# Splitting a depthwise convolution of 31 taps among four engines: six or four taps go to ScalarE and GpSimd

### What is the reference?

```python
def _causal_dwconv(x_hist, w, b):            # w: 31 taps per channel
    y = lax.conv_general_dilated(x_hist, w[:, None, :], window_strides=(1,), padding='VALID',
        dimension_numbers=('NWC', 'WIO', 'NWC'), feature_group_count=w.shape[-1])
    return y + b

def _conv_module(h, hist, w_pw1, b_pw1, w_dw, b_dw, ln_g, ln_b, w_pw2, b_pw2):
    a = h @ w_pw1 + b_pw1                                         # 1024 -> 2048
    glu = a[..., :D_MODEL] * jax.nn.sigmoid(a[..., D_MODEL:])
    full = jnp.concatenate([hist, glu], axis=1)                   # 30 rows of history
    c = jax.nn.silu(_layernorm(_causal_dwconv(full, w_dw, b_dw), ln_g, ln_b))
    return c @ w_pw2 + b_pw2, full[:, -(CONV_WIDTH - 1):]
```

### What does the change do?

ScalarE multiplies the first six taps of tiles 0 to 6 (four of tile 7) into a ring of four buffers, PROD. GpSimd adds these products up in ACCP, and also masks the halo of each GLU tile. VectorE then adds eight more taps (none for tile 7), beginning from ACCP, in an accumulator that now lies in a PSUM bank. TensorE keeps 9 of 16 steps for tiles 0 to 6 and 14 for tile 7; the tap matrices shrink with them. On ScalarE the first four products of a tile stand ahead of the copying of the previous tile's columns out of PSUM, the last two behind it. The mean of the first tile (M0) is added once by VectorE for tile 1, and by GpSimd from tile 2 on.

```diff
-DVE_STEPS = [5] * (KT - 1) + [0]
-PE_STEPS = [range(n, STEPS) for n in DVE_STEPS]
+POOL_TAPS = [6] * (KT - 1) + [4]
+DVE_TAPS = [8] * (KT - 1) + [0]
+SIDE_STEPS = [(p + d) // PHASES for p, d in zip(POOL_TAPS, DVE_TAPS)]
+PE_STEPS = [range(n, STEPS) for n in SIDE_STEPS]
+ADDS = [n - (m < 2) for m, n in enumerate(POOL_TAPS)]
+PRODUCTS = 4
...
+        ACC = PS[:, ACC_BANK, 0:LAST - HIST]
...
+        def product_added(n):
+
+            m = max(m for m in range(KT) if sum(POOL_TAPS[:m]) <= n)
+            k = n - sum(POOL_TAPS[:m])
+            return s_accp, sum(ADDS[:m]) + max(k + (m >= 2), 1)
...
+            def products(m, first, end):
+
+                for k in range(first, min(end, POOL_TAPS[m])):
+                    n = sum(POOL_TAPS[:m]) + k
+                    if n >= PRODUCTS:
+                        act.wait_ge(*product_added(n - PRODUCTS))
+                    F_(PROD[:, n % PRODUCTS, :], GLU[:, m, k:k + LAST - HIST], ACT.Copy, scale=par(PTAP + m * CW + k)).then_inc(s_prod, 1)
...
                 phases(m)
+                products(m, 0, PRODUCTS)
                 if m == 0:
                     split_hi(U_PW1 + AHEAD)
                 if m >= 1:
...
                     conv_columns(m - 1, 1)
                 if m in (1, 2):
                     split_hi(U_PW1 + m + AHEAD)
+                products(m, PRODUCTS, CW)
...
             def taps_of(m, first=0, end=None):
 
-                for k in range(PHASES * DVE_STEPS[m])[first:end]:
-                    src, tap = GLU[:, m, k:k + LAST - HIST], par(PTAP + m * CW + k)
+                dve.wait_ge(s_glu, m + 1)
+                for k in range(DVE_TAPS[m])[first:end]:
+                    at = POOL_TAPS[m] + k
+                    src, tap = GLU[:, m, at:at + LAST - HIST], par(PTAP + m * CW + at)
                     if k >= 1:
                         dve.wait_ge(s_acc, taps_done[0])
...
+                        added = ACC
                     else:
...
+                        dve.wait_ge(s_accp, sum(ADDS[:m + 1]))
+                        added = ACCP[:, :]
+                    v.scalar_tensor_tensor(ACC, src, tap, added, ALU.mult, ALU.add).then_inc(s_acc, 1)
                     taps_done[0] += 1
...
-                dve.wait_ge(s_glu0, m + 1)
-                v.tensor_tensor(GLU[:, m, 0:HALO], GLU[:, m, 0:HALO], MASK[:, 0:HALO], ALU.mult).then_inc(s_glu, 1)
                 if m == 0:
                     tail_begun()
                     taps_of(0, end=EARLY_TAPS)
...
+            def glu_masked(m):
+
+                pool.wait_ge(s_glu0, m + 1)
+                g.tensor_tensor(GLU[:, m, 0:HALO], GLU[:, m, 0:HALO], MASK[:, 0:HALO], ALU.mult).then_inc(s_glu, 1)
...
+            def add_products(m):
+
+                first = sum(POOL_TAPS[:m])
+                if m >= 1:
+                    pool.wait_ge(s_acc, DVE_TAPS_BY[m - 1] + 1)
+                for i in range(ADDS[m]):
+                    n = first + i + (m < 2)
+                    pool.wait_ge(s_prod, n + 1)
...
+                    g.tensor_tensor(ACCP[:, :], other, PROD[:, n % PRODUCTS, :], ALU.add).then_inc(s_accp, 1)
+                    added[0] += 1
+
+            pool.wait_ge(s_mask_halo, 16)
+            for m in range(KT):
+                glu_masked(m)
+                add_products(m)
```

More of the change, by code:

```diff
@@ L92 @@
 STEPS = (CW + 1) // PHASES
-DVE_STEPS = [5] * (KT - 1) + [0]
-PE_STEPS = [range(n, STEPS) for n in DVE_STEPS]
+POOL_TAPS = [6] * (KT - 1) + [4]
+DVE_TAPS = [8] * (KT - 1) + [0]
+SIDE_STEPS = [(p + d) // PHASES for p, d in zip(POOL_TAPS, DVE_TAPS)]
+PE_STEPS = [range(n, STEPS) for n in SIDE_STEPS]
+DVE_TAPS_BY = [sum(DVE_TAPS[:m]) + (m >= 2) for m in range(KT)]
+ADDS = [n - (m < 2) for m, n in enumerate(POOL_TAPS)]
+PRODUCTS = 4
 TAPW = max(len(r) for r in PE_STEPS) * P
@@ L147 @@
 TURNED = [(88, [0, 88, N0 - 88]), (N3 // 2, [0, N3 // 2])]
+ACC_BANK = 5
 MEAN_BANK, SQUARE_BANK, MU_BANK, RSTD_BANK, IDLE_BANK = 0, 5, 3, 5, 6
@@ L200, in build @@
             TAIL = sb("TAIL", [P, KT, NX - LAST], F32, s)
-            ACC = sb("ACC", [P, LAST - HIST], F32, s)
+            ACCP = sb("ACCP", [P, LAST - HIST], F32, s)
+            PROD = sb("PROD", [P, PRODUCTS, LAST - HIST], F32, s)
             SUMC = sb("SUMC", [P, N0], F32, s)
@@ L455, in build @@
         s_acc = sem("conv_dve_tap_added")
+        s_prod = sem("conv_tap_product_ready")
+        s_accp = sem("conv_tap_product_added")
         s_conv = sem("conv_taken")
@@ L943, in taps_of, with mean_of_first_added @@
             def taps_of(m, first=0, end=None):
-                for k in range(PHASES * DVE_STEPS[m])[first:end]:
-                    src, tap = GLU[:, m, k:k + LAST - HIST], par(PTAP + m * CW + k)
+                dve.wait_ge(s_glu, m + 1)
+                for k in range(DVE_TAPS[m])[first:end]:
+                    at = POOL_TAPS[m] + k
+                    src, tap = GLU[:, m, at:at + LAST - HIST], par(PTAP + m * CW + at)
                     if k >= 1:
                         dve.wait_ge(s_acc, taps_done[0])
-                    if k == 0 and m == 0:
-                        v.tensor_scalar(ACC[:, :], src, tap, None, ALU.mult).then_inc(s_acc, 1)
-                    else:
-                        v.scalar_tensor_tensor(ACC[:, :], src, tap, ACC[:, :] if k else M0[:, 0:LAST - HIST],
-                                               ALU.mult, ALU.add).then_inc(s_acc, 1)
+                        added = ACC
+                    else:
+                        dve.wait_ge(s_accp, sum(ADDS[:m + 1]))
+                        added = ACCP[:, :]
+                    v.scalar_tensor_tensor(ACC, src, tap, added, ALU.mult, ALU.add).then_inc(s_acc, 1)
                     taps_done[0] += 1
+            def mean_of_first_added():
+                dve.wait_ge(s_acc, taps_done[0])
+                v.tensor_tensor(ACC, ACC, M0[:, 0:LAST - HIST], ALU.add).then_inc(s_acc, 1)
+                taps_done[0] += 1
             def take_conv(m):
@@ L959, in take_conv @@
                                        TAIL[:, m, :], ALU.mult, ALU.add)
-                added = ACC if DVE_STEPS[m] else M0
-                dve.wait_ge(s_acc, taps_done[0])
+                if DVE_TAPS[m]:
+                    added = ACC
+                    dve.wait_ge(s_acc, taps_done[0])
+                else:
+                    added = ACCP[:, :]
+                    dve.wait_ge(s_accp, sum(ADDS[:m + 1]))
                 if m == KT - 1:
@@ L973, in take_conv @@
                     dve.wait_ge(s_rest, m + 1)
-                    v.tensor_tensor(CONV[:, m, 0:LAST - HIST], CONV[:, m, 0:LAST - HIST], added[:, 0:LAST - HIST], ALU.add).then_inc(s_conv, 1)
+                    v.tensor_tensor(CONV[:, m, 0:LAST - HIST], CONV[:, m, 0:LAST - HIST], added, ALU.add).then_inc(s_conv, 1)
             def first_mean_taken():
@@ L1023, in _ @@
                     taps_of(m - 1, EARLY_TAPS if m == 1 else 0)
+                    if m == 2:
+                        mean_of_first_added()
                     take_conv(m - 1)
@@ L1032, in _ @@
             v.tensor_copy(HS[:, :, HIST:CW], GLU[:, :, NX - 1:NX]).then_inc(s_cout, 1)
-            taps_of(KT - 1)
             split_lo(U_PW2 + AHEAD - 1, 0)
@@ L1381, in add_squares @@
                                     ALU.add).then_inc(s_sqa, 1)
+            def glu_masked(m):
+                pool.wait_ge(s_glu0, m + 1)
+                g.tensor_tensor(GLU[:, m, 0:HALO], GLU[:, m, 0:HALO], MASK[:, 0:HALO], ALU.mult).then_inc(s_glu, 1)
+            added = [0]
+            def add_products(m):
[5 more added lines that the diff above has]
+                    pool.wait_ge(s_prod, n + 1)
+                    if i >= 1:
+                        pool.wait_ge(s_accp, added[0])
+                        other = ACCP[:, :]
+                    elif m >= 2:
+                        pool.wait_ge(s_m0, 1)
+                        other = M0[:, 0:LAST - HIST]
+                    else:
+                        other = PROD[:, first % PRODUCTS, :]
+                    g.tensor_tensor(ACCP[:, :], other, PROD[:, n % PRODUCTS, :], ALU.add).then_inc(s_accp, 1)
[4 more added lines that the diff above has]
+                add_products(m)
             pool.wait_ge(s_mu, 1)
@@ L1991, in tap_matrices @@
     taps[1:CW + 1] = w
-    for m, n in enumerate(DVE_STEPS):
+    for m, n in enumerate(SIDE_STEPS):
         taps[0:PHASES * n + 1, m * P:(m + 1) * P] = 0
```

### What does the profiler show before the change?

The page is one execution under the profiler, slowest core; times in us unless marked ns, Lnnn a source line. Parts: engine busy times, 40 slices in busy tenths (PEclk is TensorE's granted clock), DMA queues, the critical chain, the costliest instruction groups (busy, mean ns, idle before and its releaser), DMA issues.

```text
span 510.9 us, 11477 instructions; the slowest of 8 cores (506.4 to 510.9 us)
## 1 busy us (share of the span) xinstructions
PE 499.5 (98%) x4280; PEld 469.7 (92%) x4280; DVE 385.3 (75%) x793; ACT 320.9 (63%) x705; POOL 139.8 (27%) x238
## 2 busy tenths in 40 slices
PE   8999999999999999999999999999999999999996
PEld 6899999989999999999999999998789999999895
DVE  3989899979978887776674865457867788886894
ACT  5665455555568887676764542512667886777873
POOL 0000000020325564444450110222332455555021
PEclk9999999979999999999999999999999999999998
DMA  8999977930975674555665452285983949999961
GB/s 209 290 297 286 292 230 239 304 119 0 190 161 196 219 246 174 203 203 196 237 240 205 158 189 98 60 256 174 215 232 113 302 153 290 325 336 316 334 240 42
DMA packets 21153, 109.41 MB, mean 214 GB/s; under 512 B 3586, under 2 KB 6658, under 8 KB 10986
## 3 DMA queue, kind: packets, MB, share of 16 engines
q1 hardware_dynamic: 21098, 108.68, 68.2%
HBM read 107.23 MB, written 1.45 MB: 213 GB/s over the span
## 4 chain that ended last, share of the span: by engine, by line
PE 58%; DVE 16%; issue 11%; POOL 6%; DMA 4%; ACT 2%; SPq 1%; DVEq 0%; POOLq 0%; ACTq 0%
PE PS L1476 14%; PE PS L1478 13%; PE PS L1492 13%; DVE ACC L952 5%; DMA RAW<-in_w_pw 4%; PE PS L1504 4%; DVE LO L878 3%; POOL SL L1398 3%; PE PS L1740 3%; PE PS L1826 2%; PE PS L1553 2%; PE PS L1515 2%; POOL T L1409 2%; PE PS L1775 1%; POOL GK L1407 1%
## 5 line engine op out<-in xcount | busy, mean ns | idle before, releaser
L878 DVE TENSOR_TENSOR LO<-RAW,HI 128x1024 bf16<-128x1024 f32 (+1 forms) x115 | 150.6, 1329 | 11.2 <-ACT HI L626 11.0
L626 ACT ACTIVATE HI<-RAW 128x1024 fp32r<-128x1024 f32 (+1 forms) x113 | 125.0, 1127 | 26.1 <-PE PS L1492 12.5
L1476 PE MATMUL PS<-HP,HI 128*128 128x260 f32 (+2 forms) x464 | 122.7, 297 | 0.0
L1478 PE MATMUL PS<-HP,HI 128*128 128x260 f32 (+2 forms) x464 | 117.5, 287 | 0.0
L1476 PEld LDWEIGHTS PS<-HP,HI 128*128 128x128 f32 x464 | 87.5, 189 | 1.1 <-DVE MF L1157 0.3
L1478 PEld LDWEIGHTS PS<-HP,HI 128*128 128x128 f32 x464 | 87.4, 188 | 0.1
L1398 POOL TENSOR_TENSOR SL<-SL,RS 128x260 f32<-128x260 f32 (+1 forms) x44 | 53.2, 1209 | 63.8 <-ACT SL L758 63.8
L1492 PE MATMUL PS<-HB,LO 128*128 128x260 bf16 (+2 forms) x464 | 63.3, 278 | 0.0
L1492 PEld LDWEIGHTS PS<-HB,LO 128*128 128x128 bf16 x464 | 40.5, 97 | 9.2
L1476 PE MATMUL PS<-MIDH,HI 128*128 128x260 f32 x176 | 43.2, 286 | 0.0
L1478 PE MATMUL PS<-MIDL,HI 128*128 128x260 f32 x176 | 42.5, 282 | 0.0
(11 more groups left out here) (232 smaller groups left out, 1015.8 us busy)
## 6 DMA issues: line engine op xcount, KB each, us to landing
RAW<-in_w_in SPq DMA_DIRECT2D x37, 1024.0 KB, 6.6
RAW<-in_w_dn SPq DMA_DIRECT2D x14, 1408.0 KB, 8.9
RAW<-in_w_pw SPq DMA_DIRECT2D x11, 1024.0 KB, 12.9
TAPS<-in_w_taps SPq DMA_DIRECT2D x11, 704.0 KB, 12.3
RAW<-in_w_q SPq DMA_DIRECT2D x4, 1024.0 KB, 7.2
XRAW<-in_w_in SPq DMA_DIRECT2D x4, 1024.0 KB, 6.9
RAW<-in_w_o SPq DMA_DIRECT2D x3, 1024.0 KB, 6.0
XRAW<-in_w_dn SPq DMA_DIRECT2D x2, 1408.0 KB, 13.1
```

The source lines that it names most:

```text
L626: F_(HI[:, u % PARTS, lo:hi], raw_unit(u)[:, lo:hi], ACT.Copy).then_inc(s_hi, 1)
L878: v.tensor_tensor(LO[:, u % PARTS, lo:hi], raw_unit(u)[:, lo:hi], HI[:, u % PARTS, lo:hi].bitcast(F32), ALU.subtract).then_inc(s_lo, 1)
L1476: mm(out, HI[:, u % PARTS, w], hi[:, k, c:], start=k == 0, stop=False)
L1478: mm(out, HI[:, u % PARTS, w], lo[:, k, c:], start=False, stop=False)
```

### How long did it take before?

| | |
|---|---|
| time, median of 3 runs | 512.45 us (511.62 to 513.22) |
| span of the profiled execution (slowest core) | 510.9 us |
| busy share: TensorE / VectorE / ScalarE / GpSimd | 98% / 75% / 63% / 27% |
| 25 to 50 us: TensorE, VectorE, ScalarE, GpSimd busy; DMA share | 25.00, 21.81, 16.33, 0.00 us; 0.98 |
| 75 to 100 us: the same | 25.00, 22.71, 13.55, 0.00 us; 0.85 |
| granted TensorE clock from 25 to 100 us, and from 100 to 125 us | 1.00 and 0.86 |
| one tap on VectorE (L952), mean of 63 | 490 ns |
| a scaled copy of 262 columns on ScalarE (L748), mean of 44 | 453 ns |

### What was expected?

TensorE and VectorE were taken to set a round's pace. Some 8 us lost at the start, 1 to 2 while rounds 2 and 3 settle, 0.9 won in tile 7: +8.5 us, so 521 us, range 514.5 to 526.5.

### Did it help?

Slower: a run takes 2.8% more time than it did.

The change made the kernel slower: 526.3 us, median of 5 runs, against 511.6 us for the kernel before beside it. The ratio is 1.028 (95% interval 1.026 to 1.029), so the rise is 14.7 us. The profiled execution of the changed kernel has a span of 524.0 us, against 510.9. One of the five runs (577.7 us) and every run of the changed kernels of the last two experiments had cores at a lowered clock, so for those experiments the median span of the cores whose mean granted clock was 0.97 or more is compared, and called the median core span.

A forecast was written before the change was run, and what follows sets the result against it.

The forecast's parts named there:

- both places of the loss: Round 0, some 8 us lost at the start, and the steady round, where TensorE's gain is not won back.
- what a steady round costs: Loop from GLU to GLU: 11.0 us, beside 10.97 before and TensorE's 10.4 after, so nothing won back.
- tile 7: Last tile, with 4 of the 32 removed TensorE steps: 0.9 us won.
- The start: Round 0: VectorE's early taps of tile 0 wait for six products and five sums; some 8 us lost.
- 1 to 2 more while rounds 2 and 3 settle: Rounds 2 and 3, behind the start: a further loss of 1 to 2 us.
- The path behind the GLU: Steady round, GLU to VectorE's sum: mask 0.7, phase copies 1.4, products 1.7, columns 1.6, waits 0.2, together 5.6 us.
- From the sum to the end of the next GLU: Steady round on VectorE, second part of the loop: 5.4 us, as read from the kernel before.
- The rival of 508 us: GpSimd and ScalarE keep up, start costs under 3 us, TensorE's 7.4 us come through mostly; chance of faster 0.09.

The follow-up runs named there:

- the last two experiments: Changed kernel with GpSimd's sums 4 columns wide and early taps moved, 512.3 us; the same with columns ahead of products, 506.4 and 506.0 us (median core spans).
- the first three experiments: Changed kernel with tile 0's early taps moved to round 1, 521.89 us; with previous tile's columns taken ahead of four products, 526.32 us; with both, 521.44 us.

### Why was the prediction right?

The prediction was 521 us, slower, with a range to 526.5; measured were 526.3 us (from 511.6). The direction and both places of the loss were right. The size was held by little: the rise was 14.7 us where 8.5 had been forecast, and 526.3 lies 0.2 us inside the range. One term was mis-sized, what a steady round costs, and one, tile 7, had the wrong sign. Counted from the GLU of tile 0 (the end of a tile's dense part) as the median of the eight cores, the loss was 8.1 us up to tile 3, 5.2 us from tile 3 to tile 7, and 1.1 us from there to the first dense product behind the layer norm.

**The main cause.** Six of the 31 taps went to a relay, ScalarE to GpSimd to VectorE, and VectorE, which sets the pace of a round together with TensorE, came to wait at it and to be slowed by it. TensorE's share did shrink, by 32 steps of 0.23 us (a step is one pair of taps for half of a tile's channels), 7.4 us. The relay cost more. With only the early taps of the first tile moved out of its way the kernel took 521.9 us, 4.4 us less; with only GpSimd's sums made 4 columns wide, every wait kept and the sum of the other 256 columns left out, it took 519.6 us, 6.7 us less. With both, the median span of the cores at full clock was 512.3 us against 523.2, so the two add. With ScalarE taking the previous tile's columns out of PSUM ahead of its products as well it was 506.2 us, less than the 508 us of the kernel before. That last edit alone, with the sums at full width, gave nothing (526.3 us). In the kernel with all three edits the stretch up to tile 3 is still 2.9 us longer than before (31.4 in place of 28.5 us); what makes up this rest was not tested.

**The start: forecast about 8 us lost and 1 to 2 more while rounds 2 and 3 settle, measured 8.1 in all.** The forecast was that VectorE waits in the first round for the whole relay, and that its low weight halves for round 2 then begin near 35 us in place of 28.5. They began at 34.2 us. The convolution of tile 1 was to begin about 8 us late; it began at 44.9 in place of 37.8 us. Nothing more was lost while rounds 2 and 3 settled: the GLUs of tiles 2 and 3 are both 7.5 us late in the traces of the slowest cores.

**The path behind the GLU: forecast 5.6 us, measured 5.64.** GpSimd's mask, the phase copies, four products and the columns stand one behind the other before VectorE's sum: from the end of one GLU at 85.48 to the sum at 91.12 us.

**From the sum to the end of the next GLU: forecast 5.4 us as before, measured 6.5.** This is the step that was mis-sized. The forecast took VectorE's own operations as unchanged. The two low halves of the weights (each a subtraction of 128x1024 elements) took 1.76 us each and not 1.22, so the round took 12.2 us and not the forecast's 11.0. Over the four rounds from tile 3 to tile 7 that lost 5.2 us where the forecast had nothing, the larger part of the gap between 521 and 526.3 us. With GpSimd's sums narrow the halves took 1.22 us again and the round was 11.1 us.

**Why it was missed.** The forecast read from the kernel before only that GpSimd is slowed beside VectorE (1.28 us on average for 260 columns) and priced its sums so; it did not ask for the opposite. The traces show a rule by which either engine can pay: the one whose operation starts second. In the changed kernel's trace, from 28 to 118 us, nine weight halves began while a sum of GpSimd was under way; they took 1.75 to 1.77 us and ended 1.08 to 1.09 us behind the end of that sum. Two began ahead of a sum; they took 1.22 us, and the sum ended 0.6 us behind them. In a steady round the two take turns: a sum starts at 91.86, the first half at 91.93 us (1.76 us), the last sum at 92.75 (1.53 us in place of 0.74), the second half at 93.62 (1.76 us). The kernel before already had the case: at 134.94 us a half that began 0.1 us behind the start of a GpSimd operation took 1.76 us. The Trainium skill, SBUF — State Buffer, "Who interferes with whom", says that a VectorE instruction with two SBUF inputs contends with a GpSimd instruction that reads SBUF, and that one with at most one SBUF input outside the two-port modes does not. The trace agrees: the halves (RAW and HI, both in SBUF) go from 1.22 to 1.76 us, while the taps with their accumulator in PSUM stay at 0.49 us beside GpSimd. By that page's section "SBUF: two separate sides" whichever of the two starts first has the pair of ports for its whole instruction, and the other waits. The trace agrees with that too, by the order of starts and ends just given.

**Tile 7: forecast 0.9 us won, measured 1.1 lost with the layer norm behind it.** The last convolution has 28 steps in place of 32. Its phases were ready only when TensorE had idled 3.9 us, and from 110 to 116 us the granted clock was 0.52, close to the lower of its two levels:

```profile
110.00:116.00 6.00, 4.56 (x21) 4.59 (x22) 4.58 (x11) 5.16 (x14) 3.50 (x5) 0.52 0.33 120
```

(Columns: stretch, length, busy us of TensorE, its weight loads, VectorE, ScalarE and GpSimd, clock, DMA share, GB/s.) The 28 steps ran from 111.4 to 120.5 us, 9.1 us, where 0.23 us a step makes 6.4:

```profile
111.44 6.11 PE L1654 MATMUL PS<-XP,TAPS 128*128 128x130 f32 x28 [3.90 <-issue]
117.38 3.29 PE L1654 MATMUL PS<-XP,RAW 128*128 128x130 f32 x28
```

So about 2.6 us went to the clock here, and no term of the forecast had it. Its price in the kernel's time is smaller, as the kernel before has a lowered clock just behind its own last convolution (0.68 from 106 to 113 us): the first dense product comes 12.8 us late (126.77 in place of 113.98), hardly more than the GLU of tile 7 (12.7). Nor does the idling always cost clock. The slowed first half of this convolution (4.8 to 6.1 us in place of 3.4) is seen on all eight cores of the changed kernel, but with the early taps moved all eight cores idle the same 3.9 us, and six then take 4.9 to 5.0 us for it and two 3.4 us.

**The rival of 508 us**, in which GpSimd and ScalarE keep up and TensorE's gain comes through, was rejected for the right reason: a kernel near it was reached only with the early taps, the order on ScalarE and the slowing by GpSimd all taken away.

### What carries over to other kernels?

Before work is handed to an idle engine, follow the result back: where it re-enters the busy engine's program, that engine waits for the whole relay, and in-order queues put every other duty of the relay's engines into that wait. Price the slowing in both directions: in these traces the operation that starts second pays, so ask not only how slow the idle engine is beside the busy one, but which of the busy engine's operations will start while the idle engine's chain is running, above all those with two SBUF inputs. And an edit that takes a wait away and gains nothing is not proof that the wait was free; another cost may have taken its place, so try it again with that cost removed.

### What did the runs show of the hardware that was not expected?

- VectorE's subtraction of 128x1024 float32 with two SBUF inputs took 1.76 us when it started while a GpSimd sum was under way and 1.22 us otherwise; 128x262 sums in SBUF took up to 0.97 us in place of 0.43. A multiply-add of 128x260 with its accumulator in PSUM took 0.49 us in either case, and 0.49 us with its accumulator in SBUF in the kernel before.
- In the kernel before, from 140 to 200 us, the same subtraction took 1.22 us (median of 23) while GpSimd was at work in the same stage and its 260-column products took 1.28 us on average, 0.65 to 1.36. There the subtraction had started first each time that the two met (158.99 us, and the product at 159.36, for one), and GpSimd paid; in the changed kernel, with five sums one behind the other across the halves, nine of the eleven halves that met a sum had started second, and VectorE paid. No run changed the order of starts alone; that it decides is read from the traces of five kernels (the one before, the changed one, and those of the first three experiments, with the sums at full width): on all cores, between 28 and 200 us, each of the 392 subtractions that started with more than 0.1 us of a GpSimd operation still to run took 1.75 us or more, and each of the other 1305 took 1.23 us or less.
